# Splitting the first four v tiles of a PEER mixer by token tile, and moving the v-row loads up in the queue

**Profiler page.** One profiled execution on the slowest core, in us unless ns is written; L12 is line 12 of the kernel. 1 busy time (PEld: TensorE's weight loads), 2 busy tenths in 40 slices (PEclk: granted clock), 3 DMA queues, 4 the chain that ended last, 5 costly groups with the idle time before them and its releaser, 6 DMA issues. The chain is left out here.

```text
span 3368.1 us, 47579 instructions
## 1 busy us (share of the span) xinstructions
PE 3223.7 (96%) x14970; PEld 2608.7 (77%) x14970; DVE 2014.2 (60%) x4076; ACT 1241.6 (37%) x1861; POOL 1903.8 (57%) x1317
## 2 busy tenths in 40 slices
PE   8879999999998999999899979999999999999998
PEld 6557888888886888888666668888888887787887
DVE  4446767662222888888636646575742224888887
ACT  3434333333433333333425643333332223333333
POOL 0003888888887555554000005888888887555553
PEclk9989999999999999999998999999999999999999
DMA  5823656566667999999318114565666668999997
GB/s 188 289 88 103 141 125 141 117 147 143 145 145 191 334 353 352 352 355 339 123 31 288 63 36 126 117 148 119 135 145 144 146 143 264 346 353 338 353 345 273
DMA packets 396868, 680.88 MB, mean 202 GB/s; under 512 B 145008, under 2 KB 237168, under 8 KB 396528
## 3 DMA queue, kind: packets, MB, share of 16 engines
q1 hardware_dynamic: 216432, 519.89, 45.4%
q0 software_dynamic: 155648, 134.82, 20.3%
q10 hardware_dynamic: 24704, 25.17, 2.2%
HBM read 559.79 MB, written 119.93 MB: 202 GB/s over the span
## 5 line engine op out<-in xcount | busy, mean ns | idle before, releaser
L1712 POOL DMA_INDIRECT gate_matrix<-pe_misc x768 | 1286.1, 1675 | 432.8 <-issue 233.6
L404 PE MATMUL up_ps<-up_hhi,up_hi 128*128 128x512 f32 x2048 | 798.1, 390 | 0.0
L404 PE MATMUL up_ps<-up_hlo,up_hi 128*128 128x512 f32 x2048 | 796.8, 389 | 0.0
L404 PE MATMUL up_ps<-up_hhi,up_lo 128*128 128x512 f32 x2048 | 796.7, 389 | 0.0
L395 DVE TENSOR_TENSOR up_lo<-up_raw,up_hi 128x1024 fp32r<-128x1024 f32 x256 | 314.0, 1227 | 755.7 <-ACT up_hi L391 686.7
L1959 PE MATMUL ex_psy<-ex_vh,ex_ah 128*128 128x512 f32 x1536 | 603.7, 393 | 24.9 <-DVE ex_al L2333 24.5
L1959 PE MATMUL ex_psy<-ex_vl,ex_ah 128*128 128x512 f32 x1536 | 600.5, 391 | 0.0
L1959 PE MATMUL ex_psy<-ex_vh,ex_al 128*128 128x512 f32 x1536 | 600.2, 391 | 0.0
L1722 POOL DMA_INDIRECT ex_gv<-in_v,ga_at x256 | 265.3, 1036 | 344.6 <-DVE x_sb L2312 329.8
L404 PEld LDWEIGHTS up_ps<-up_hhi,up_lo 128*128 128x128 f32 x2048 | 384.5, 188 | 79.9
L404 PEld LDWEIGHTS up_ps<-up_hlo,up_hi 128*128 128x128 f32 x2048 | 384.6, 188 | 79.1
(11 more groups left out here) (352 smaller groups left out, 3680.6 us busy)
## 6 DMA issues: line engine op xcount, KB each, us to landing
up_raw<-in_uT SPq DMA_DIRECT2D x256, 512.0 KB
ro_wq<-in_v SPq DMA_DIRECT2D x256, 512.0 KB
gelu<-up_z SPq DMA_DIRECT2D x256, 256.0 KB
pe_misc<-gelu SPq DMA_DIRECT2D x256, 192.0 KB
ex_gm<-gate_matrix SPq DMA_DIRECT2D x128, 384.0 KB
gate_matrix<-ga_at ACTq DMA_DIRECT2D x8, 3072.0 KB, 12.5
gate_matrix<-ga_at SPq DMA_DIRECT2D x8, 3072.0 KB, 23.0
ro_wq<-in_peer_wq SPq DMA_DIRECT2D x32, 512.0 KB
```

The lines of the kernel that those rows point to most:

```text
L404: last = pe.matmul(self.ps[:, a, :], w[:, a, dc, :], h[:, dc, :], start=(dc == 0 and m == 0), stop=(dc == DC - 1 and m == 2))
L1712: pool.indirect_dma_start(place, bass.IndirectOffsetOnAxis(ap=to[:, j:j + 1], axis=0), gates[:, j:j + 1], None, compute_op=ALU.add).then_i ...
```

**Starting point.**

| | before |
|---|---|
| median of 3 runs | 3368.72 us (3364.08 to 3369.83) |
| profiled execution, its own time | 3369.87 us |
| span of the profile | 3368.1 us |
| TensorE busy | 3223.7 us, 96% of the span |
| VectorE busy | 2014.2 us, 60% |
| GpSimd busy | 1903.8 us, 57% |
| ScalarE busy | 1241.6 us, 37% |
| v-tile products of TensorE (L1959), first to last start | 1076.4 us (layer 0) to 3356.4 us (layer 1) |
| DMA traffic | 680.88 MB, 202 GB/s over the span |

**Computes.**

```python
def peer(h, w_q, sub_keys, u_tab, v_tab):          # shortened
    q = (xc @ w_q).reshape(ch, PEER_HEADS, 2, half)
    s = jnp.einsum('thpd,hpnd->thpn', q, sub_keys)
    v1, i1 = lax.top_k(s[:, :, 0], PEER_TOPK)
    v2, i2 = lax.top_k(s[:, :, 1], PEER_TOPK)
    cand = v1[..., :, None] + v2[..., None, :]      # top 16 of these 256: vals, ci
    e = i1[ci // 16] * N_KEYS + i2[ci % 16]
    g = jax.nn.softmax(vals, axis=-1)
    act = jax.nn.gelu(jnp.einsum('td,thkd->thk', xc, u_tab[e])) * g
    return jnp.einsum('thk,thkd->td', act, v_tab[e])
```

**Patch.** Three things are done. The first four v tiles are worked off in two parts: first the two token tiles 0 and 1 (256 columns), whose gates are loaded as soon as those two token tiles are scattered, then token tile 2 for all four. TensorE does 12 of the 18 products of each of the four tiles, then the remaining 6 of each; the signals that free the operand buffers are given by the second part. At the switch, the loads of v tiles 2 and 3 go between the last three gelu stores of the queue. In the loop over the other tiles, both v loads of a pair come ahead of the wait for the weights and of the load of the gates, and the two gelu loads come last.

```diff
+SE = (TD - 1) * P
@@ queue (SyncE)
+            def load_first_g(toks, par, signal):
+                sp.dma_start(gm[:, par, :, toks], gmat[:, par * GT:(par + 1) * GT, toks]).then_inc(signal.sem, 16)
-            for done in ga.scattered:
+            for done in ga.scattered[:TD - 1]:
                 sp.wait_ge(done.sem, done.base + 16 * PH * TOPK)
             for par in range(2):
-                load_g(par, par)
-            for t in range(NK - GT - 1, NK):
-                up.keep(sp, zmat, t, t % GT)
+                load_first_g(slice(0, SE), par, s_["early_gates"])
+            up.keep(sp, zmat, NK - GT - 1, (NK - GT - 1) % GT)
             for a in range(GT):
                 sp.wait_ge(v_lo.sem, GT + v_lo.free(a))
                 load_v(GT + a, a)
+                up.keep(sp, zmat, NK - GT + a, a)
+            sp.wait_ge(ga.scattered[TD - 1].sem, ga.scattered[TD - 1].base + 16 * PH * TOPK)
+            for par in range(2):
+                load_first_g(slice(SE, SD), par, g_loaded[par])
             for s in up.kept:
                 sp.wait_ge(s.sem, s.base + s.credit + 16 * NK // GT)
             with sp.Fori(1, NG // 2) as i:
                 for par in range(2):
                     g = i * 2 + par
+                    for a in range(GT):
+                        sp.wait_ge(v_lo.sem, g * GT + v_lo.free(a))
+                        load_v(g * GT + a, a)
                     sp.wait_ge(weighted.sem, g * GT + weighted.free(GT - 1))
                     load_g(g, par)
                     for a in range(GT):
-                        sp.wait_ge(v_lo.sem, g * GT + v_lo.free(a))
-                        load_v(g * GT + a, a)
                         load_z(g * GT + a, par, a)
@@ TensorE
-            products(0, 0, first=True)
-            products(1, 1)
+            def outputs(tile, some):      # the three products of each output bank in `some`
+                ...
+            for tile in range(2 * GT):
+                pe.wait_ge(v_lo.sem, v_lo.done(tile))
+                pe.wait_ge(s_["early"].sem, s_["early"].done(tile))
+                outputs(tile, range(NO - 2))
+            for tile in range(2 * GT):
+                pe.wait_ge(weighted.sem, weighted.done(tile))
+                outputs(tile, range(NO - 2, NO)).then_inc(summed.sem, 1)
@@ ScalarE
-            high_a(0, 0, 0)
+            high_first(0)                 # high part of columns 0:SE
             up.gelu(act, NK - 2, 0)
-            high_a(1, 0, 1)
+            high_first(1)
             up.gelu(act, NK - 1, 1)
             for a in range(GT):
                 high_v(GT + a, 1, a)
-                high_a(GT + a, 1, a)
+                high_first(GT + a)
+            for tile in range(2 * GT):    # high part of columns SE:SD
+                ...
@@ VectorE
+            def first_iteration():
+                for tile in range(2 * GT):    # low part of v, gelu * gate and its low part, columns 0:SE
+                    ...
+                for tile in range(2 * GT):    # gelu * gate and its low part, columns SE:SD, frees the buffers
+                    ...
-            iteration(0)
+            first_iteration()
```

More of the change, by code:

```diff
@@ L1690, in __init__ @@
         self.scattered = [k.sig(f"ga_scattered{t}") for t in range(TD)]
-        self.counts = {"added": HK, "weighed": HK // 4, "mul": NK, "ah": NK, "ended": 2 * TD}
+        self.counts = {"added": HK, "weighed": HK // 4, "mul": NK, "ah": NK, "ended": 2 * TD,
+                       "early_mul": 2 * GT, "early_ah": 2 * GT, "early": 2 * GT, "early_gates": 2 * 16}
         self.s = None
@@ L1949, in _, with products @@
                     up.product(pe, i * GT + (G0 + a), a)
-            def products(g, par, first=False, final=False):
+            def products(g, par, final=False):
                 for a in range(GT):
@@ L1959, in products @@
                             last = pe.matmul(psy[:, o, :], w[:, par, a, toks], v[:, par, a, cols],
-                                             start=(first and a == 0 and m == 0), stop=(final and a == GT - 1 and m == 2))
+                                             start=False, stop=(final and a == GT - 1 and m == 2))
                         if final and a == GT - 1:
@@ L1964, in products @@
                         last.then_inc(summed.sem, 1)
-            products(0, 0, first=True)
-            products(1, 1)
+            def outputs(tile, some):
+                par, a = tile // GT, tile % GT
+                for o in some:
+                    t, h = o // 2, o % 2
+                    cols, toks = slice(h * 512, (h + 1) * 512), slice(t * P, (t + 1) * P)
+                    for m, (w, v) in enumerate(((ah, vh), (ah, vl), (al, vh))):
+                        last = pe.matmul(psy[:, o, :], w[:, par, a, toks], v[:, par, a, cols],
+                                         start=(tile == 0 and m == 0), stop=False)
+                return last
+            for tile in range(2 * GT):
[5 more added lines that the diff above has]
+                outputs(tile, range(NO - 2, NO)).then_inc(summed.sem, 1)
             with pe.Fori(1, NG // 2 - 1) as i:
@@ L2068, in _, with high_first @@
                     up.high(act, i * GT + (G0 + ST + GT + a), a)
+            def high_first(tile):
+                par, a = tile // GT, tile % GT
+                act.wait_ge(s_["early_mul"].sem, s_["early_mul"].done(tile))
+                act.activation(ah[:, par, a, 0:SE], zz[:, par, a, 0:SE], ACT.Copy).then_inc(s_["early_ah"].sem, 1)
             high_v(0, 0, 0)
             high_v(1, 0, 1)
-            high_a(0, 0, 0)
+            high_first(0)
             up.gelu(act, NK - 2, 0)
-            high_a(1, 0, 1)
+            high_first(1)
             up.gelu(act, NK - 1, 1)
@@ L2076, in _ @@
                 high_v(GT + a, 1, a)
-                high_a(GT + a, 1, a)
+                high_first(GT + a)
+            for tile in range(2 * GT):
+                par, a = tile // GT, tile % GT
+                act.wait_ge(s_["mul"].sem, s_["mul"].done(tile))
+                act.activation(ah[:, par, a, SE:SD], zz[:, par, a, SE:SD], ACT.Copy).then_inc(s_["ah"].sem, 1)
             with act.Fori(1, NI) as i:
@@ L2313, in add_row, with iteration @@
                                          in1=x[:, TD, :], op0=ALU.mult, op1=ALU.add).then_inc(s_["added"].sem, 1)
-            def iteration(i, rows=None):
+            def first_iteration():
+                for tile in range(2 * GT):
+                    par, a = tile // GT, tile % GT
+                    part = zz[:, par, a, 0:SE]
+                    dve.wait_ge(v_hi.sem, v_hi.done(tile))
+                    dve.tensor_tensor(vl[:, par, a, :], vr[:, a, :], vh[:, par, a, :].bitcast(F32), ALU.subtract).then_inc(v_lo.sem, 1)
+                    dve.wait_ge(s_["early_gates"].sem, s_["early_gates"].base + 2 * 16)
+                    dve.wait_ge(z_loaded[par][a].sem, z_loaded[par][a].base + 16)
+                    dve.tensor_tensor(part, part, gm[:, par, a, 0:SE], ALU.mult).then_inc(s_["early_mul"].sem, 1)
+                    dve.wait_ge(s_["early_ah"].sem, s_["early_ah"].done(tile))
+                    dve.tensor_tensor(al[:, par, a, 0:SE], part, ah[:, par, a, 0:SE].bitcast(F32),
+                                      ALU.subtract).then_inc(s_["early"].sem, 1)
+                for tile in range(2 * GT):
+                    par, a = tile // GT, tile % GT
+                    part = zz[:, par, a, SE:SD]
+                    dve.wait_ge(g_loaded[par].sem, g_loaded[par].base + 16)
+                    dve.tensor_tensor(part, part, gm[:, par, a, SE:SD], ALU.mult).then_inc(s_["mul"].sem, 1)
+                    dve.wait_ge(s_["ah"].sem, s_["ah"].done(tile))
+                    dve.tensor_tensor(al[:, par, a, SE:SD], part, ah[:, par, a, SE:SD].bitcast(F32),
+                                      ALU.subtract).then_inc(weighted.sem, 1)
+            def iteration(i, rows):
                 for par in range(2):
@@ L2327, in iteration @@
                         dve.tensor_tensor(zz[:, par, a, :], zz[:, par, a, :], gm[:, par, a, :], ALU.mult).then_inc(s_["mul"].sem, 1)
[L2328 to L2331, removed]
+                        if q == 0:
+                            weigh(*rows)
+                        add_row(*rows, q)
                         dve.wait_ge(s_["ah"].sem, g * GT + s_["ah"].done(a))
```

**Forecast.** The loop over v tiles was to be paced by gelu loads behind the second v load's buffer wait: about +225 us, less 15 at the switch, sum +210; predicted 3575 us, 8 times in 10 between 3460 and 3665.

**After the run.** New time over old: 1.0821, so slower.

The changed kernel takes 3640.78 us (median of 4 runs, 3637.55 to 3653.13) where the kernel before takes 3366.4 us (4 runs, 3361.98 to 3369.83): a ratio of 1.0821, 95% interval 1.0805 to 1.0838, or some 274 us slower. The spans of the two traces differ by 3639.1 - 3368.1 = 271 us.

What follows compares the result with a forecast made beforehand.

Steps and rivals of the forecast that it cites:

- its terms of 2.2 and 0.3 us: Loop over v tiles: multiply at 6.2 us instead of 4.0, less 0.3 us of vanished waits; nearly 2 us per pair.
- The round trip: Loop over v tiles: first gelu tile leaves 1.0 us after the low part, lands in 5.2; multiply at 6.2, not 4.0.
- Waits that vanish in return: Loop over v tiles: some 0.3 us of waits elsewhere vanish in each pair.
- The switch: Switch from u to v tiles: products fill TensorE's idle time, gaining 10 us in layer 0 and 5 in layer 1.

**Why the prediction was right, and which of its terms were mis-sized.**

The prediction was 3575 us, slower with a chance of 0.92, from a loop over v tiles that costs 225 us and a switch from u to v tiles that gains 15. The direction and the mechanism of the loop held. The loop costs about 280 us, and the switch gains less than was put down: in the trace with the split alone 3.5 us instead of 10 in layer 0, and nothing instead of 5 in layer 1. The sum was also rounded: its terms of 2.2 and 0.3 us give 1.9 us for a pair and 236 us for 124 pairs, where it has 225, and 3368.7 + 210 is 3579, where it has 3575.

The main cause is the order of the loads in the loop over the v tiles. With nothing but that order changed in the kernel before, it took 3670.31 us instead of 3369.89; with nothing but that order put back in the changed kernel, it took 3362.61 us. The loads are issued by one queue in program order. The second v load of a pair waits until VectorE has freed a raw buffer, and the change put the gates and the gelu tiles of the pair behind that wait. VectorE itself needs them one tile later, so it waits for a landing that it has itself released, once in each pair: 402.9 us in 123 waits. A pair went from 8.21 and 8.33 us to 10.51 and 10.55, and 62 pairs in each of the two layers make 280 us. With the gates alone put back ahead of both v loads, and the gelu loads still behind them, the kernel took 3468.04 us: 173 us come from where the gates stand, and the 105 us from 3362.61 to 3468.04 from where the gelu loads stand.

That the wait in front of the second v load is what counts, and not a v load ahead of the gates as such, is shown by the kernel that lets only the first v load go ahead: 3366.28 us, 7.2 us of such waits. The page "DMA: Bandwidth & Descriptors" of the Trainium skill, section "Anatomy of one DMA — SWDGE (gpsimd) path", says that DMA engines do not wait on semaphores and that any such wait happens on the issuing sequencer before dispatch. The traces agree: in a pair of layer 0 of the changed kernel the gate load left at 1509.33 us, 0.52 us after the v load that it stood behind, though its own buffer had been free since 1500.41, 8.9 us earlier (the end of the low part of the weights that frees it).

Point by point:

- The round trip. The prediction let the first gelu tile leave 1.0 us after the low part that frees the buffer, and gave it 5.2 us to land, so that the multiply would come 6.2 us after that low part instead of 4.0: a stall of 2.2 us. The 5.2 was an estimate; the rows before show one landing, of 7.35 us. Measured in a pair of layer 0, the tile left 1.23 us after the low part (1509.85 against 1508.62), and in the chain of layer 1 its 62 landings have a median of 5.46 us. VectorE, which no longer waits for v tiles, is ready for it 3.55 us after the low part and not 4.0 (1516.19 less a wait of 4.02, against 1508.62). The stall is 3.28 us in a pair on the average, not 2.2. This is the term that was mis-sized.
- Waits that vanish in return. The prediction allowed 0.3 us for a pair. VectorE's waits for the high part of v went from 126.0 us, of which 10.9 lay at the switch of layer 0, to almost nothing: about 0.9 us for each of 124 pairs, since a v tile now lies ready by the time VectorE is let go. The two errors go against each other, so that the net is 2.2 to 2.3 us for a pair instead of the 1.8 that 225 us come to.
- The switch. The prediction gave 10 us to layer 0 and 5 to layer 1. With the split alone the kernel gained 3.7 to 9.8 us (3362.61 us against 3369.89), and its trace does not put all of that at the switches. In layer 0 the wait for the last gates did vanish, and the 20 us of which TensorE had been idle for 10.4 are full, but a new wait of 8.9 us stands behind the split, where only 6 of 18 products for each of four tiles are left to cover the preparation of the fifth; TensorE's waits at that switch went from 15.2 to 11.9 us. From the last product of the u tiles to the last of the v tiles, layer 0 took 540.1 us instead of 543.6. In layer 1 TensorE's waits at the switch went from 4.4 to 6.3 us, and the 217th of its 2304 v products started 57.6 us after the last u product, where it had started 57.1 us after it: no gain at that switch. The step that failed is that the time TensorE fills would be time gained.
- What holds up the fifth tile differs: in the changed kernel VectorE is idle for 4.3 us before that tile's multiply and then waits 5.7 us for the gathered gelu values of the fourth token tile; with the loop's order put back, its low part waits for a v load that left at 1085.84 us instead of 1076.38. In both traces the tile's first product starts at 1098.1 us, but neither wait was taken away in a run of its own.
- Not settled: the kernel with the split alone also runs its layer-1 pairs at 8.20 us instead of 8.33, worth 62 x 0.13 = 8 us. In its trace layer 1 took 533.6 us instead of 539.9, from the last u product to the last v product, and as the switch gained nothing there, these 6.3 us lie in the loop. One trace of each kernel doesn't tell this from scatter.

The length of the landing changed with what was issued just ahead of it. With the gates first again and only the gelu loads behind the second v load, the landings in the chain of layer 1 have a median of 4.56 us instead of 5.46, and the kernel took 3468.04 us. The same page of the Trainium skill, section "Queues, rings and completion order", says that descriptors are consumed in ring order on each DMA engine. Shorter landings with the 384 KB of gates issued ahead of the v loads, and no longer right ahead of the gelu tile, agree with that; no run takes the gates away from the queue, so the ring order itself is not shown.

**What to carry to other kernels.**

A wait in a queue that issues in program order is a wait for every load behind it. Before a load is moved ahead, ask who frees its buffer, and whether that engine needs one of the loads that now stand behind the wait: if so, the lead of those loads shrinks to one round trip, and the loop runs at the pace of the round trip while every unit shows idle time. And work that fills an idle stretch is a gain only if the stretch behind it doesn't run dry: look at what the next buffer waits for.

**What was not expected of the hardware.**

The gelu load's landing did not follow the load of the DMA engines. In layer 1 of the changed kernel it took 5.46 us (median of 62), and the DMA share from 3100 to 3300 us was 0.76; with the gates put back ahead of both v loads it took 4.56 us (median of 56), and the share from 3100 to 3300 us was 0.89. The only landing that the chain of the kernel before shows took 7.35 us at 0.97. TensorE's granted clock showed means of 0.93 to 0.98 of its upper level (2.4 GHz) over stretches of 100 us of the slowed loop of layer 0, in which TensorE was busy for 83 to 87%; before the change it was busy throughout and the mean was 1.00, and with the gates first again it was busy for 92% from 1200 to 1500 us and the mean was 1.00 too. No wait of VectorE for TensorE shows in that loop, so nothing here says that it cost time.
